# Constant products on TensorE in the waits of a fused ten-block kernel

### Which function is being tuned?

```python
def sublayer(x, shift, scale, gate, g_pre, g_post, fn, res_weight):
    h = rmsnorm_2(x, g_pre) * (1 + scale[:, None, :]) + shift[:, None, :]
    return x + res_weight * gate[:, None, :] * rmsnorm_2(fn(h), g_post)

def swiglu(h, w_gu, w_down):
    gate, up = jnp.split(h @ w_gu, 2, axis=-1)
    return (jax.nn.silu(gate) * up) @ w_down
```

### What does the change do?

`pe_busy` issues n float32 products of the constant tile of ones (128x128) with the first 256 columns of the constants (the identity and the ones) into a PSUM region that the next group of products overwrites. `pe_busy_turn` does the same into bank 4 once the stage's gate row has been copied out. Calls of the two are put in front of waits: in front of the transposes and of the first products of the feed-forward and linear attention stages, in front of the first stage's transposes, the sums of squares of the mLSTM heads, the last head's numerators, and the last product of the query latent that precedes the key product. Nothing else differs; the inserted results are read by nobody.

```diff
@@ -233,6 +233,16 @@
         def mm(out, lhsT, rhs, start):
             return nc.tensor.matmul(out, lhsT, rhs, start=start, stop=True, skip_group_check=True)
 
+        def pe_busy(pe, out, n):
+
+            for _ in range(n):
+                mm(out, ones, con[:, 0:SEQ], True)
+
+        def pe_busy_turn(pe, stage, n):
+
+            pe.wait_ge(s_crow, 2 * STAGES.index(stage) + 2)
+            pe_busy(pe, bank[4][:, 0:SEQ], n)
+
         def mm3(out, c, s, rhi, rlo, start):
 
             wh, wl = w_hi(c, s * P, (s + 1) * P), w_lo(c, s * P, (s + 1) * P)
@@ -352,10 +362,11 @@
                     act.wait_ge(s_stat, n)
                 nc.scalar.activation(sq(n)[:, j], src(j), ACT.Square).then_inc(s_sq, 1)
 
-        def pe_stat(pe, n):
+        def pe_stat(pe, n, busy=0):
             before = sum(NORMS[:n])
             if n:
                 pe.wait_ge(s_ln, n)
+            pe_busy(pe, bank[7][:, (n % 2) * SEQ:(n % 2 + 1) * SEQ], busy)
             for j in range(NORMS[n]):
                 pe.wait_ge(s_sq, before + j + 1)
                 ins = mm(bank[7][:, (n % 2) * SEQ:(n % 2 + 1) * SEQ], ones, sq(n)[:, j], j == 0)
@@ -743,6 +754,7 @@
             c0, name = C_FFN[f], f"f{f}"
 
             pe.wait_ge(s_lo, c0 + 2)
+            pe_busy(pe, bank[4][:, 0:SEQ], 4)
             for t in range(2):
                 for k in range(DT):
                     pe.wait_ge(s_h, U[name] + (2 + k + 1 if t else k // 4 + 1))
@@ -801,8 +813,9 @@
             pe.wait_ge(s_hid, FT * (f + 1))
             pre = NEXT[f"f{f}"]
             pe_out_last(pe, (c0 + FT + last, c0 + FT + last + 1), 2 * last, hid_hi, hid_lo,
-                        (lambda: pe_pre(pe, pre, 0)) if f else None)
+                        (lambda: (pe_busy_turn(pe, name, 5), pe_pre(pe, pre, 0))) if f else None)
             if f == 0:
+                pe_busy_turn(pe, name, 4)
                 pe_pre(pe, pre, 0)
             if f == 4:
                 pe_pre(pe, None, 1)
@@ -953,6 +966,7 @@
                 if k == 4:
                     pe.wait_ge(s_in[1], 32)
                     pe_stat(pe, N_X1)
+            pe_busy(pe, bank[4][:, 0:SEQ], 6)
             pe.wait_ge(s_mrow, 4)
             for m in range(FIRST_MODS):
                 ins = nc.tensor.transpose(bank[4][:, 4 * m:4 * m + 4], mrow[:, m * P:(m + 1) * P], ident[0:4, 0:4])
@@ -1030,6 +1044,9 @@
 
                 pe.wait_ge(s_gw2, h + 1)
                 if h >= 2:
+                    if h == HEADS - 1:
+                        pe.wait_ge(s_ad, HEADS)
+                        pe_busy(pe, bank[5][:, 0:SEQ], 6)
                     pe.wait_ge(s_y, 2 * h - 2)
                 for v in range(2):
                     for st in range(4):
@@ -1083,7 +1100,7 @@
                 if h + 2 < HEADS:
                     rows(h + 2)
                 numerators(h)
-                pe_stat(pe, N_LSTM + h)
+                pe_stat(pe, N_LSTM + h, (5, 4, 1, 1)[h])
             pe.wait_ge(s_ad, HEADS)
             pe.wait_ge(s_y, 2 * HEADS - 2)
             pe_gate_row(pe, "lstm", (5, 6))
@@ -1572,6 +1590,7 @@
             pe_gate_row(pe, "gla", (4, 5))
             for j in range(2, 4):
                 out_chunk(j)
+            pe_busy_turn(pe, "gla", 4)
             pe_pre(pe, "f2", 0)
 
         flat = lambda x: x.rearrange("p a b -> p (a b)")
@@ -1848,6 +1867,7 @@
             pe_stat(pe, N_KVL)
             pe.wait_ge(s_h, U["mla"] + 10)
             pe_pair(pe, DQ, 2)
+            pe_busy(pe, bank[3][:, 0:SEQ], 11)
             pe.wait_ge(s_lo, DQ_UQ + 1)
             for k in range(DT):
                 ins = mm3(bank[3][:, 0:SEQ], DQ_UQ, k, hhi[:, k], hlo[:, k], k == 0)
@@ -1983,6 +2003,7 @@
                     pe_out_chunk(pe, c + j, 2 * j, hhi, hlo, j == 0)
                 else:
                     pe_out_last(pe, (c + 3,), 6, hhi, hlo)
+            pe_busy_turn(pe, "mla", 4)
             pe_pre(pe, "f4", 0)
 
         def act_mla(act):
@@ -2100,6 +2121,7 @@
         @block.tensor
         def _(pe):
             pe_lstm(pe)
+            pe_busy_turn(pe, "lstm", 3)
             pe_pre(pe, "f0", 0)
             pe_swiglu(pe, 0)
             pe_rest(pe)
```

### Where does the old version spend its time?

How to read it: one execution, slowest core, us unless ns; L and a number is a source line. 1 busy time by engine, 2 the same in 40 slices (tenths; PEclk the granted TensorE clock), 3 DMA queues, 4 the chain that set the end, 5 groups by cost and what they waited for, 6 DMA issues and landing times.

```text
span 1502.7 us, 19113 instructions
## 1 busy us (share of the span) xinstructions
PE 1396.1 (93%) x7530; PEld 1195.5 (80%) x7530; DVE 1132.1 (75%) x1559; ACT 800.9 (53%) x1170; POOL 1.4 (0%) x6
## 2 busy tenths in 40 slices
PE   5989987899998999989989999989999896899997
PEld 4978876788876888878968888868887785688886
DVE  6787696699875988678677988679997764587653
ACT  6613534666636655365466555386554643665542
POOL 0000000000000000000000000000000000000000
PEclk9999998999999999999999999999999999999999
DMA  9576313477783887856544888849988530465551
GB/s 384 204 259 233 122 67 126 164 267 262 259 336 113 320 305 285 299 208 246 200 154 163 316 292 297 304 159 337 325 311 319 176 140 1 140 255 211 184 191 56
DMA packets 62713, 337.78 MB, mean 225 GB/s; under 512 B 6928, under 2 KB 9360, under 8 KB 34208
## 3 DMA queue, kind: packets, MB, share of 16 engines
q1 hardware_dynamic: 62160, 335.35, 61.6%
q0 software_dynamic: 288, 1.05, 0.2%
q10 hardware_dynamic: 176, 0.16, 0.0%
HBM read 335.49 MB, written 1.05 MB: 224 GB/s over the span
## 4 chain that ended last, share of the span: by engine, by line
PE 65%; DVE 17%; DMA 8%; ACT 7%; issue 3%; SPq 0%; ACTq 0%; DVEq 0%
PE bank L234 63%; DVE wlo L230 6%; DMA mring<-m_stream 6%; DVE mring L675 2%; DMA raw<-w_stream 2%; ACT T L545 1%; ACT whi L223 1%; ACT rstd L493 1%; ACT SGC L845 1%; DVE GU L885 1%; DVE T L907 1%; DVE rd L1338 1%; PE bank L480 1%; DVE SGC L896 1%; DVE SGC L893 1%
## 5 line engine op out<-in xcount | busy, mean ns | idle before, releaser
L234 PE MATMUL bank<-hh,whi 128*128 128x512 f32 (+1 forms) x2192 | 674.3, 368 | 16.0 <-DVE wlo L230 15.5
L230 DVE TENSOR_TENSOR wlo<-raw,whi 128x2048 fp32r<-128x2048 f32 x219 | 500.1, 2287 | 68.6 <-ACT whi L223 68.4
L234 PE MATMUL bank<-hh,wlo 128*128 128x256 f32 x1896 | 532.1, 281 | 0.0
L223 ACT ACTIVATE whi<-raw 128x2048 fp32r<-128x2048 f32 x219 | 418.0, 1913 | 160.7 <-PE bank L234 84.1
L234 PEld LDWEIGHTS bank<-hh,whi 128*128 128x128 f32 x2192 | 395.1, 190 | 93.9 <-DVE wlo L230 17.2
L234 PEld LDWEIGHTS bank<-hh,wlo 128*128 128x128 f32 x1896 | 360.2, 190 | 0.0
L675 DVE SCALAR_TENSOR_TENSOR mring<-mring,con 128x1024 f32<-128x1024 f32 x160 | 195.0, 1220 | 52.4 <-DMA mring<-m_stream 52.1
L234 PE MATMUL bank<-whi,hid_hi 128*128 128x512 f32 x440 | 173.7, 395 | 3.6 <-DVE wlo L230 3.6
L234 PE MATMUL bank<-whi,hh 128*128 128x512 f32 x480 | 163.1, 411 | 13.9 <-DVE hh L570 13.3
L234 PE MATMUL bank<-whi,hid_lo 128*128 128x512 f32 x440 | 172.6, 392 | 0.0
L234 PE MATMUL bank<-wlo,hid_hi 128*128 128x512 f32 x440 | 172.5, 392 | 0.0
(11 more groups left out here) (290 smaller groups left out, 1267.1 us busy)
## 6 DMA issues: line engine op xcount, KB each, us to landing
raw<-w_stream SPq DMA_DIRECT2D x219, 1024.0 KB, 5.4
mring<-m_stream SPq DMA_DIRECT2D x192, 512.0 KB, 5.0
con<-const_d SPq DMA_DIRECT2D x1, 1472.0 KB, 10.8
XF<-xT SPq DMA_DIRECT2D x1, 1024.0 KB, 13.2
XC<-ctxT SPq DMA_DIRECT2D x1, 1024.0 KB, 12.5
y<-OUT SPq DMA_DIRECT2D x4, 256.0 KB, 2.9
cb<-c_row POOLq DMA_DIRECT2D x1, 512.0 KB, 7.4
con<-c_row POOLq DMA_DIRECT2D x1, 512.0 KB, 4.0
```

The costliest lines, as they stand in the source:

```text
L223: nc.scalar.activation(w_hi(c, 0, CW), raw[:, c % RAW_SLOTS], ACT.Copy).then_inc(s_hi, 1)
L230: nc.vector.tensor_tensor(w_lo(c, 0, CW), raw[:, c % RAW_SLOTS], w_hi(c, 0, CW).bitcast(f32), ALU.subtract).then_inc(s_lo, 1)
L234: return nc.tensor.matmul(out, lhsT, rhs, start=start, stop=True, skip_group_check=True)
```

### How long did it take before?

| | before |
|---|---|
| median of 3 runs | 1506.56 us (1504.69 to 1509.45) |
| the profiled execution's own time | 1504.5 us |
| its span | 1502.7 us |
| mean granted TensorE clock | 0.973 |
| TensorE busy | 1396.1 us (93%) |
| TensorE weight loads busy | 1195.5 us (80%) |
| VectorE busy | 1132.1 us (75%) |
| ScalarE busy | 800.9 us (53%) |
| TensorE's share of the chain that ended last | 65% |
| DMA | 337.78 MB, mean 225 GB/s |

### What did the forecast say?

TensorE was taken to bound the kernel (65% of the chain of waits its own work); seams, numerators, key product and first stage made 21 us, about 60% expected: 1506.6 - 12.5 = 1494 us, range 1485 to 1503.

### What happened to the run time?

New time over old: 0.9963, so close to no change.

| | before | after |
|---|---|---|
| median of 14 executions each | 1507.44 us (1501.67 to 1513.09) | 1503.28 us (1495.94 to 1507.23) |
| ratio, 95% interval | | 0.9963 [0.9948, 0.9979] |
| profiled execution's own time | 1504.5 us | 1503.38 us |
| its span | 1502.7 us | 1501.6 us |
| mean granted TensorE clock | 0.973 | 0.986 |

The change makes the kernel faster by 0.37%, or 5.6 us (1507.44 x 0.0037), with an interval of 3.2 to 7.8 us. The ratio is that of the means; the medians lie 4.2 us apart. The forecast was 12.5 us.

The account below looks back on a forecast made before the run.

Parts of the forecast that it names:

- the last head's numerators: Numerators of the last head: 6.54 us against 3.72 us at full clock for the same 16 products, 2.8 us to be had.
- the key product: At the key product, a 5.91 us wait is followed by clock 0.50; about 2.3 us to be had, wait filled under half.
- The mechanism: At the seams TensorE's granted clock falls to 0.50 (1.2 GHz); products added into waits may bring the full clock.
- they fit, and delay nothing: Behind the second feed-forward stage, five products take 1.2 of a 2.85 us wait, four 0.9 of 1.54 us, without delay.
- 60% of its sum: Whole kernel: about 60% of the 21 us to be had was expected, 12.5 us.
- eight seams: Seams between stages, where TensorE starts the next products late and slowly: eight, each with 1.7 to 2.1 us to be had.
- The price of a product: Each inserted 128x256 plain float product: 0.23 us at full clock (3.72 us / 16), 0.41 us at half speed.
- The first stage: At the first stage's transposes, about 2.5 us to be had.
- the head norms: Products at the head norms bring almost nothing, as VectorE sets the chain there.
- The strongest way to the other side: Clock drops anyway, four products take 1.6 us of 1.54, some ten places lose 0.5 us each: 1512 us; slower 0.06.

### Why was the prediction too high?

**The mechanism was right, for most of the places.** The forecast said that TensorE's clock falls to the lower level at the seams and that products in the waits keep it up. The mean granted clock rose from 0.973 to 0.986, and the time at the lower level fell from about 81 to 42 us. With the products at the seams alone the kernel took 1501.7 us against 1507.6 before, ratio 0.9962 [0.9944, 0.9980].

**The step that failed is "they fit, and delay nothing".** The forecast said this of the inserted products in their waits; it was worked out at one seam and taken for all places. Two groups stand on the path. The six products in front of the last head's numerators come, in TensorE's program order, behind the wait for VectorE's weights (`s_gw2`), not ahead of it. TensorE idles 3.50 us, its clock drops to 0.50, and then it works off products that nobody needs for 5.49 us; the numerators themselves get shorter, 4.08 us for 6.53, but the section, from VectorE's release to the sum of squares, grew from 7.09 to 9.84 us. The forecast booked 2.8 us as gain here (before it took 60% of its sum); 2.75 us were lost. The five in front of the last transposes of the last stage stand where TensorE had not waited at all; they pushed the end back by 2.15 us and gave 0.63 back. The forecast seems to count this place as one of eight seams, at a gain of 1.7 to 2.1 us.

These two groups are the main cause of the shortfall, and it was shown from both sides. Without these two groups the changed kernel took 1493.6 us, ratio 0.9916 [0.9887, 0.9944], a gain of 12.7 us where the whole change gives 5.6. With only these two groups added to the kernel before, it took 1511.9 us, ratio 1.0036 [1.0015, 1.0057], a loss of 5.4 us. So the measured outcome is what the other groups gain, 12.7 us with an interval of 8.4 to 17.0, less what the two misplaced groups cost: 4.3 us by their sections in the profiles, 5.4 us (2.3 to 8.6) when added alone, 7 us when taken away.

**The seams were sized too high as well.** The forecast booked each at 1.7 to 2.1 us. By the two profiles, from the arrival of the normalised tokens to the same product of the next stage in both, three of the seven seams between stages won 1.7 to 1.9 us, and the other four 0.9, 0.6, 0.2 and -1.4: 5.8 us in all. The loss is at the seam behind the first feed-forward stage. There the filled waits moved the idle time to the next wait, 1.06 us before and 2.50 after, in which nothing was inserted; the clock fell to 0.50 behind it, and the products from there to the stage's next chunk of weights took 11.16 us for 9.75. The seam behind the mLSTM stage is alike: its first products won 1.56 us (6.63 to 5.07), and the 32 behind the next wait, for weights, lost 1.47 (5.92 to 7.39). The three other kernels that had the products at these seams took 0.5 to 1.6 us more at the first one than the kernel before, and in two of them the 32 products took 7.3 and 7.5 us. That the idle time moved is read from the traces, one execution of each kernel; no run filled these waits too.

**The price of a product was half of the true one.** The forecast divided 3.72 us by the 16 records of a timeline line and took 0.23 us for a product. The loops there issue 8 products; a plain float32 product leaves two records, and the 93 inserted products leave 186 in the profile. Five inserted products are `x10` and take 2.32 us, 0.46 us each at full clock, and six at the low clock 5.49 us, 0.92 each. The trace agrees with the Trainium skill, "FP8 and Floating Point Precision", section "TensorE Precision Notes", which states that true float32 takes four passes through the array: 0.46 us for 256 columns at 2.4 GHz is 4.3 cycles a column. At the seams this error did no harm, since the waits had room: behind the second feed-forward stage the five products left 0.58 us of a wait of 2.85, and the first product behind the four others started 3.52 us after the tokens' arrival, where it was 3.62 before. At the key product it helped, as the eleven filled 4.91 us of the wait and not less than half of it; the clock stayed at 1.00, and the piece of 165 records on the chain fell from 25.71 to 23.25 us, 2.46 us. In two runs without the eleven products the piece took 24.82 and 25.07 us, so they bring 1.6 to 2.5 us; the forecast booked about 2.3 before its 60%. On the path it doubled the cost.

**The first stage gave less than booked, the head norms nothing, which was forecast.** The transposes of the first stage still fell into a low stretch (0.50 from 42 to 44 us), and the products behind them began 1.0 us earlier (44.21 us for 45.21), where 2.5 us were booked. At the head norms of the mLSTM stage the chain runs on VectorE: from its weighted scores of one head to the normalising of the next it took 23.67 us before (187.28 to 210.95) and 23.67 after (185.59 to 209.26).

**The strongest way to the other side**, a clock that drops all the same so that ten seams overrun, did not come: in the changed kernel TensorE still waited 0.36 to 1.12 us for the tokens after the inserted products, at all seven seams between stages.

**The direction came as forecast, the size did not.** Two groups were taken for gains and were losses. Without them the change gives 12.7 us, close to the forecast of 12.5 us for the whole, and that is partly luck: the 60% of 21 us was an estimate. Of its reasons one held, that parts of the gain fall into other waits, and one did not, as the key product's wait was filled by 4.91 of its 5.91 us. By the profiles the key product gave more than 60% of its booking, the seams and the first stage less, and the interval reaches from 8.4 to 17.0 us.

### What carries over to other kernels?

To fill a wait of an in-order engine, put the filler ahead of the wait that releases last, and look in the profile whether the instruction behind it shows idle time at all; where it showed none, the filler was nearly all cost, 2.15 us for 0.63. With the six products moved ahead of their wait the numerators took 3.72 us instead of 6.65 without any, though the whole time did not show it (1497.2 us against 1493.6, with intervals that overlap). Price the filler by a loop whose count is known from the code, not by the records of a timeline, and at the low clock as well, since it ran at that clock where it came after the wait. When a change has many places, take each place's wait from the trace, one by one, before one of them stands for all, and look at the wait behind it too: work that is done sooner can lengthen the next wait.

### What was not expected of the hardware?

The low stretches come in the traces at partly filled waits too, not only at long ones: before the change the clock fell at the seam behind the second feed-forward stage, where no single wait was longer than 2.85 us and TensorE did work between them (0.50 from 658 to 660 us). After the change it fell behind a single wait of 2.50 us at the seam behind the first (0.50 from 472 to 474 us). The Trainium skill, "TensorE: Matmul & The Clock Gate", section "What's actually happening", puts the gate down to how busy the array has been, and the trace agrees: with the seam behind the second stage filled the clock there is 1.00.

At a granted clock of 1.00 the up-projection of a feed-forward stage has two paces, which hold for the whole stage. Its 624 products took 111.0 us in some stages and 112.9 us in others. The chain of before, and then that of after, for the last stage:

```profile
1331.08 111.02 PE bank L234 x624
```

```profile
1327.14 112.92 PE bank L234 x624
```

In the profile of before the stages f3 and f4 ran at 111.0 us and f1 and f2 at 112.9; in that of after only f3 ran at 111.0; in the run with the seams alone f1 and f3 did. So it changes from profile to profile, each of one execution of another kernel, by 1.9 us a stage. Nothing here shows what sets it. It is one reason why two profiles, 1502.7 and 1501.6 us long, lie nearer together than the medians, and why the spans of two single executions say little on a change of this size.
